# Three of four tile pairs of a down projection by seven products of quarters, in two of four groups of each layer

## The chip, the cores and the metric

The kernel runs on one core of a Trainium2 chip. The metric is the device time of one execution in microseconds (us), as the median of the runs made. TensorE (PE) does the matrix products, VectorE (DVE), ScalarE (ACT) and GpSimd (POOL) prepare its operands and take its results away, and SyncE (SP) issues most of the loads. The kernel is written engine by engine: each engine has one list of instructions that it works off in order, and semaphores hold the lists together.

## The reference

Two layers of a decoder trunk, over 576 rows (64 of the sample, 512 of the prompt), all in fp32. The change touches the last line of a layer only, the MLP:

```python
x = layer_norm(DEEPNORM_ALPHA * x + merged @ w_out, ln1_g, ln1_b)
hdn = jnp.square(jax.nn.relu(x @ w_up))                              # (rows, 4096)
x = layer_norm(DEEPNORM_ALPHA * x + hdn @ w_down, ln2_g, ln2_b)      # (rows, 1024)
```

## The kernel before, in words

**Products.** Activations lie transposed: 1024 features as 8 tiles of 128 partitions, 576 rows along the free axis, in two halves of 288 columns (`COLS[0]`, `COLS[1]`). Every fp32 operand is split into a rounded high part and the low rest, and a product is three matmuls: high by high, high by low, low by high. An output tile (128 features, 576 rows) made plainly by `product` is 8 contraction tiles x 3 x 2 halves = 48 matmuls of 288 columns (L583), so a pair of them is 96.

**Seven products.** A pair of output tiles can be made from quarters, the weight block cut 2x2 (half of the contraction, one of two tiles) and the activations cut 2x2 (half of the contraction, half of the rows). Strassen's scheme in Winograd's form needs seven products of quarters where eight are plain: 7 x 4 contraction tiles x 3 = 84 matmuls (`seven_products`, L1108). In exchange sums have to be made of weight quarters (`weight_sum` on VectorE into PSUM banks `qb`, called `t_sum`, then `seven_high` on ScalarE and `sum_low` on VectorE, while GpSimd makes the low parts of the three unsummed quarters in `raw_low`), and of activation quarters, once for all pairs that use the same activations. The products meet in PSUM banks `gp` and are drained by `keep_part` (ScalarE, to `part`) and `quarter_out` (VectorE).

**The MLP** of a layer goes in four groups `g` of 1024 hidden features. A group is an up projection (8 output tiles, 4 pairs) and the down projection that adds 8 output tiles into the residual `r`. Group 0 is plain. In groups 1, 2 and 3 the up projection goes by seven products, its activation sums `s_hi` and `s_lo` are made once, during group 0's down projection (`row_sums`, `sums_high`, `row_sums_low`). All down projections are plain: `product` waits for a split weight tile in one of four slots (`split_done`) and for its PSUM banks (`pair_free`), `down` on VectorE adds the tile to `r`.

**After a pair `p` of the up projection** VectorE squares the relu in place (`squared`, into `relu` for even `p`, `relu_odd` for odd), ScalarE rounds it to `b_hi`, and the low part `b_lo` is made by GpSimd (`hidden_low`, pairs 0 to 2) or VectorE (pair 3, L2255). `hid_ready` counts these; the first down tile waits for it contraction tile by contraction tile.

**GpSimd at the end of an up projection** has made the low parts for pair 3, waits until the first two products of pair 3 have freed slot 0, and then runs `split_four` (L463 high, L466 low, one 128x1024 tile each), with `hidden_low` of pair 2 between its first and second tile. Loads of weights are issued by SP a half of `stage` (1 MB) at a time, as soon as that half has been split.

The order of the work around the change is fixed by hand: by these lists and the semaphores.

## Time and profile before

| | |
|---|---|
| median of 3 runs | 2133.83 us (2133.41 to 2134.04) |
| the profiled execution, its own time | 2133.78 us |
| its span (first to last instruction) | 2132.0 us |
| PE busy | 2110.7 us, 99% of the span |
| DVE, ACT, POOL busy | 1047.8, 524.8, 1310.8 us (49%, 25%, 61%) |
| granted TensorE clock | 0.998 of full speed |
| share of L583 and L1108 in the chain that ended last | 53% and 13% |

The span is what the profile's views sum up to, the time is about 1.8 us more. PE is busy nearly throughout, so the time is the sum of PE's work plus the gaps in which it waits. Busy time of the other engines costs nothing as long as PE does not wait for it. A matmul's own duration (some 295 ns) overlaps with the next one, so its cost is read from starts or from a row that groups many.

### The profile page before, as it was taken

Reading aid. Unit: us, or ns where it says so; the run is one execution under the profiler, and the core shown is the slowest. Engines: PE = TensorE matmul, PEld = TensorE weight load, DVE = VectorE, ACT = ScalarE, POOL = GpSimd, SP = SyncE. Lnnn points to the kernel's source line nnn. Section 1 sums busy time; section 2 is a strip of 40 time slices with the busy share of each in tenths; the row PEclk is TensorE's granted clock in tenths of the full one; section 3 lists DMA queues with packets and bytes.
Section 4 is the critical chain, followed back from the end, with each engine's and each line's share of the span. In section 5 each row is a group of like instructions: output and inputs, shape, how many; then the busy total and the mean of one; then the engine's idle time right before and its main releaser. Section 6 shows DMA issues by size and latency. Waiting matters only on the chain.

```text
span 2132.0 us, 38066 instructions
## 1 busy us (share of the span) xinstructions
PE 2110.7 (99%) x15716; PEld 2049.1 (96%) x15716; DVE 1047.8 (49%) x1669; ACT 524.8 (25%) x935; POOL 1310.8 (61%) x1549
## 2 busy tenths in 40 slices
PE   8999999999999999999999999999999999999997
PEld 8898999999999999999998989999999999999997
DVE  6156300543378873626781571006424787726257
ACT  4121011031014141414241210210410141514133
POOL 6744558645683947466757346676457748475574
PEclk9999999999999999999999999999999999999999
DMA  5415324234321323222323153332352313222331
GB/s 174 134 54 168 125 84 139 70 110 156 102 99 60 99 80 100 80 83 80 96 72 118 60 172 106 116 122 71 110 178 80 100 59 101 80 80 80 99 100 45
DMA packets 200324, 215.41 MB, mean 101 GB/s; under 512 B 5600, under 2 KB 192992, under 8 KB 200160
## 3 DMA queue, kind: packets, MB, share of 16 engines
q1 hardware_dynamic: 170688, 172.84, 25.3%
q10 hardware_dynamic: 29472, 40.20, 5.5%
q8 instruction: 125, 2.05, 0.4%
q14 instruction: 39, 0.32, 0.0%
HBM read 199.06 MB, written 13.97 MB: 100 GB/s over the span
## 4 chain that ended last, share of the span: by engine, by line
PE 96%; DVE 3%; ACT 0%; ACTq 0%; issue 0%; POOL 0%; DVEq 0%
PE gp L583 53%; PE gp L1108 13%; PE gp L606 9%; PE gp L597 7%; PE qb L686 7%; PE gp L760 3%; PE qb L760 2%; PE gp L950 1%; PE gp L938 1%; PE qb L726 1%; DVE r L2158 1%; DVE x_lo L2064 0%; DVE r L2058 0%; DVE r L2055 0%; DVE m_lo L1666 0%; DVE m_hi L1665 0%
## 5 line engine op out<-in xcount | busy, mean ns | idle before, releaser
L466 POOL TENSOR_TENSOR w_lo<-stage,w_hi 128x256 fp32r<-128x256 f32 x1008 | 816.4, 841 | 91.9 <-ACT w_hi L1202 71.6
L463 POOL TENSOR_SCALAR w_hi<-stage 128x1024 fp32r<-128x1024 f32 x240 | 253.0, 1054 | 500.2 <-PE gp L583 246.3
L583 PE MATMUL gp<-x_hi,w_hi 128*128 128x288 f32 x1408 | 324.5, 295 | 0.0
L583 PE MATMUL gp<-b_hi,w_hi 128*128 128x288 f32 x1408 | 322.2, 296 | 0.0
L583 PE MATMUL gp<-x_hi,w_lo 128*128 128x288 f32 x1408 | 321.6, 293 | 0.0
L583 PE MATMUL gp<-x_lo,w_hi 128*128 128x288 f32 x1408 | 321.5, 293 | 0.0
L583 PE MATMUL gp<-b_lo,w_hi 128*128 128x288 f32 x1408 | 319.2, 293 | 0.0
L583 PE MATMUL gp<-b_hi,w_lo 128*128 128x288 f32 x1408 | 319.2, 293 | 0.0
L583 PEld LDWEIGHTS gp<-x_hi,w_hi 128*128 128x128 f32 x1408 | 232.6, 188 | 2.2 <-issue 2.1
L583 PEld LDWEIGHTS gp<-b_hi,w_hi 128*128 128x128 f32 x1408 | 232.0, 188 | 2.4 <-issue 2.2
L583 PEld LDWEIGHTS gp<-x_lo,w_hi 128*128 128x128 f32 x1408 | 232.7, 188 | 0.6 <-issue 0.5
L583 PEld LDWEIGHTS gp<-b_lo,w_hi 128*128 128x128 f32 x1408 | 231.9, 188 | 1.0 <-issue 1.0
L583 PEld LDWEIGHTS gp<-x_hi,w_lo 128*128 128x128 f32 x1408 | 232.7, 188 | 0.0
L583 PEld LDWEIGHTS gp<-b_hi,w_lo 128*128 128x128 f32 x1408 | 231.9, 188 | 0.0
L498 POOL TENSOR_TENSOR w_lo<-stage,w_hi 128x256 fp32r<-128x256 f32 x144 | 106.3, 764 | 178.3 <-ACT w_hi L1599 178.3
L1189 ACT ACTIVATE gate<-gp,vec 128x576 f32<-128x576 f32 x48 | 35.6, 742 | 350.9 <-PE gp L583 299.1
L597 PE MATMUL gp<-x_hi,w_hi 128*128 128x288 f32 x384 | 118.1, 308 | 0.0
L2170 DVE TENSOR_TENSOR r<-r,gp 128x576 f32<-128x576 f32 x48 | 36.2, 754 | 166.4 <-PE gp L583 166.4
L1108 PE MATMUL gp<-s_hi,w_hi 128*128 128x288 f32 x384 | 113.3, 295 | 0.0
L1108 PE MATMUL gp<-s_lo,w_hi 128*128 128x288 f32 x384 | 113.3, 295 | 0.0
L597 PE MATMUL gp<-x_lo,w_hi 128*128 128x288 f32 x384 | 113.2, 295 | 0.0
L1108 PE MATMUL gp<-s_hi,w_lo 128*128 128x288 f32 x384 | 113.1, 295 | 0.0
(299 smaller groups left out, 4331.2 us busy)
## 6 DMA issues: line engine op xcount, KB each, us to landing
stage<-in_w_in SPq DMA_DIRECT2D x54, 1024.0 KB, 5.4
stage<-in_w_up SPq DMA_DIRECT2D x32, 1024.0 KB, 5.3
stage<-in_w_down SPq DMA_DIRECT2D x32, 1024.0 KB, 5.1
stage<-in_w_in SPq DMA_DIRECT2D x40, 256.0 KB, 4.4
stage<-in_w_ret_out SPq DMA_DIRECT2D x8, 1024.0 KB, 5.1
stage<-in_w_mem_kv SPq DMA_DIRECT2D x8, 1024.0 KB, 5.2
stage<-in_w_out SPq DMA_DIRECT2D x8, 1024.0 KB, 5.1
s_in_c<-in_ret_state ACTq DMA_DIRECT2D x8, 512.0 KB, 5.7
```

What stands on the lines that cost most here:

```text
L463: nc.gpsimd.tensor_scalar(hi, raw, 1.0, 1.0, ALU.mult, ALU.mult).then_inc(hi_done, 1)
L466: ins = nc.gpsimd.tensor_tensor(lo[:, k:k + 2, :], raw[:, k:k + 2, :], hi[:, k:k + 2, :].bitcast(F32), ALU.subtract)
L498: ins = nc.gpsimd.tensor_tensor(lo[:, k:k + 2, :], raw[:, k:k + 2, :], hi[:, k:k + 2, :].bitcast(F32), ALU.subtract)
L583: last = mm(gp[:, 2 * (i % 2) + half, 0:HALF], w[:, i % 4, k * P:(k + 1) * P], x(k, half), start=(k == n == 0), stop=(k == nk - 1 and n == 2))
L597: last = mm(gp[:, 2 * i + half, 0:HALF], w[:, t % 4, k * P:(k + 1) * P], x[:, k, COLS[half]], start=(k == n == 0), stop=(k == KT - 1 and n ...
L606: last = mm(gp[:, j, 0:HALF], w[:, j, k * P:(k + 1) * P], x(k, half), start=(k == n == 0), stop=(k == KT - 1 and n == 2))
L686: return mm(out, lhsT, rhs, start=start, stop=stop, **({"skip_group_check": True} if shared else {}))
L726: return nc.tensor.transpose(out, in_, ident[0:p, 0:p])
L760: last = mm(value_bank(j, t), x, value_rows(w, s, k % 2), start=(k == n == 0), stop=(k == KT - 1 and n == len(terms) - 1))
L1108: last = mm(gp[:, bank, 0:HALF], seven_slot(w, n)[:, k, :], x[k], start=(start and k == m == 0), stop=(k == 3 and m == 2), **({} if start ...
L1189: ins = act_fn(halves(gate[:, i, :]), pair(i % 2), ACT.Sigmoid, bias=vcol(V_BG + br * KT + tile))
L2170: vec_.tensor_tensor(halves(r[:, m, :]), halves(r[:, m, :]), pair(m % 2), ALU.add).then_inc(pair_free[m % 2], 1)
```

## The change

In groups 1 and 2 of both layers, the down projection's output tiles 0 and 1 stay plain, and tiles 2 to 7 are made as three pairs by seven products (`seven_products(g, p, True)`, p = 1, 2, 3), added to `r` in eight steps a pair (`quarter_added`). The weights go by the same functions with `down=True`. The activation quarters are here the hidden features: of each up pair `p`, its two tiles are the two halves of the contraction, and its four sums are contraction tile `p` of the summed activations. They are made pair by pair: three on GpSimd (`hidden_sums`), one on VectorE (`hidden_sum`), into the one buffer `s_raw`, rounded by ScalarE (`hidden_sums_high`), and the low part taken by VectorE (`hidden_sums_low`). `h_split` counts the finished ones, and the next pair's sums wait for it because `s_raw` is reused. Sums of pairs 0 and 1 are made inside the up projection, those of pairs 2 and 3 after it. For room, the sums of pair 3 overwrite a quarter of `x_hi` that is no longer read, and others lie over the table of constants, which ScalarE loads again (1.45 MB, once, at the start of layer 0's group 3). The DVE adds of tiles 0 and 1 become two instructions each in group 2, where the tiles lie in other banks. Group 3 and group 0 stay as they were.

The core of the diff:

```diff
+    def high_sums(k):
+        return x_hi[:, 0:4, COLS[1]] if k == 3 else h_four[:, k, :, :]
+
+    def low_sums(k):
+        if k == 3:
+            return ((0, h_more[:, :, :]), (2, h_end[:, :, :]))
+        return ((0, (h_four[:, 3, :, :], h_sum[:, :, :], x_lo[:, 0:4, COLS[1]])[k]),)
...
-    def seven_free(eng, l, g, p, n):
-        if p == 0:
-            tile_is_done(eng, l, T_FF + 16 * g - 4 + n // 2)
+    def seven_free(eng, l, g, p, n, down=False):
+        if (down and p == 1 and n < 4) or (not down and p == 0 and g == 1):
+            tile_is_done(eng, l, first_tile(g, p, down) - (2 if down else 4) + n // 2)
         else:
-            eng.wait_ge(prod_done, 7 * pair_no(l, g, p - 1) + n + 1)
+            eng.wait_ge(prod_done, 7 * (pair_no(l, g, p, down) - 1) + n + 1)
...
-        def split_four(l, first, rows=(KT, KT), high_made=False, behind=None):
+        def split_four(l, first, rows=(KT, KT), high_made=False, behind=None, slots=RING):
             n = l * TILES + first
-            for s in range(RING):
+            for s in range(slots):
...
+        def hidden_sums(l, g, p):
+            t, no = relu_of(p), hidden_no(l, g, p)
+            (a11, a12), (a21, a22) = ([t[:, i, COLS[h]] for i in range(2)] for h in range(2))
+            pool.wait_ge(act_made, 2 * up_no(l, g, p) + 2)
+            if g == 1 and p == 0:
+                pool.wait_ge(s_split, l * 4 + 4)
+            if no:
+                pool.wait_ge(h_split, no)
+            minus = nc.gpsimd.tensor_tensor
+            minus(s_raw[:, 0, :], a21, a22, ALU.add).then_inc(h_pool, 1)
+            pool.wait_ge(h_pool, 3 * no + 1)
+            minus(s_raw[:, 1, :], s_raw[:, 0, :], a11, ALU.subtract).then_inc(h_pool, 1)
+            pool.wait_ge(h_pool, 3 * no + 2)
+            minus(s_raw[:, 3, :], a12, s_raw[:, 1, :], ALU.subtract).then_inc(h_pool, 1)
+
+        def pair_split(l, g, p, down):
+            pool.wait_ge(raw_split, 3 * pair_no(l, g, p, down) + 3)
+            pool.wait_ge(t_made, 4 * pair_no(l, g, p, down) + 4)
+            pool.sem_inc(hi_done, 2)
+            pool.sem_inc(split_done, 2)
 
...
+                    if p >= 2 and g < 3:
+                        hidden_sums(l, g, p - 2)
+                if g == 3:
+                    split_four(l, T_FF + 16 * g + 8, behind=(g, pair_no(l, g, 3)))
+                    split_four(l, T_FF + 16 * g + 12)
+                    continue
+                split_four(l, T_FF + 16 * g + 8, behind=(g, pair_no(l, g, 3)), slots=2)
+                hidden_sums(l, g, 2)
+                hidden_sums(l, g, 3)
+                for p in range(1, 4):
+                    for i in range(3):
+                        raw_low(l, g, p, i, True)
+                    pair_split(l, g, p, True)
             if not last:
                 split_four(l, TILES, high_made=True)
 
...
-            def seven_products(g, p):
-                q, half_t = pair_no(l, g, p), (T_FF + 16 * g + 2 * p) // 2
-                a, b, c = (0, 3)[p % 2], 2, 1
+            def seven_products(g, p, down=False):
+                q, half_t = pair_no(l, g, p, down), first_tile(g, p, down) // 2
+                a, b, c = other_bank(g, p, down), 2, 1
...
+                if down and p == 1:
+                    pe.wait_ge(h_split, hidden_no(l, g, 3) + 1)
...
+                kept(1, down_added, 8 * d + 1)
...
+                if seven:
+                    for p in range(1, 4):
+                        seven_products(g, p, True)
...
+                    act.wait_ge(t_made, 4 * q + (4 if down and p == 1 else i))
...
+            def hidden_sums_high(g, p):
+                no = hidden_no(l, g, p)
+                act.wait_ge(h_pool, 3 * no + 3)
+                act.wait_ge(h_dve, no + 1)
+                act_fn(high_sums(p), s_raw[:, :, :], ACT.Copy).then_inc(h_high, 1)
...
+                if g == 3 and l < DEPTH - 1:
+                    act.wait_ge(prod_done, 7 * pair_no(l, 2, 3, True) + 7)
+                    act.dma_start(table_sb[:, K_COS:K_DMP], table[:, K_COS:K_DMP]).then_inc(rope_in, 16)
+                    act.dma_start(table_sb[:, K_DMP:K_ALL], table[:, K_DMP:K_ALL]).then_inc(table_in, 16)
...
+                raw_to_bank(g, 1, True)
+                hidden_sums_high(g, 2)
+                hidden_sums_high(g, 3)
+                for n in range(7):
+                    seven_high(g, 1, n, True)
+                for p in range(1, 4):
+                    a, after = other_bank(g, p, True), (g, p + 1, True) if p < 3 else (g + 1, 0, False)
+
+                    def next_high(n):
+                        seven_high(*after[:2], n, after[2])
+
+                    raw_to_bank(*after)
+                    next_high(0)
+                    next_high(1)
+                    keep_down(g, p, 2, 1, 1)
+                    next_high(2)
+                    keep_down(g, p, 3, a, 2)
+                    for n in range(3, 7):
+                        next_high(n)
...
+            def hidden_sum(g, p):
+                t, no = relu_of(p), hidden_no(l, g, p)
+                dve.wait_ge(act_made, 2 * up_no(l, g, p) + 2)
+                if no:
+                    dve.wait_ge(h_split, no)
+                vec_.tensor_tensor(s_raw[:, 2, :], t[:, 0, COLS[0]], t[:, 0, COLS[1]], ALU.subtract).then_inc(h_dve, 1)
+
+            def hidden_sums_low(g, p):
+                no = hidden_no(l, g, p)
+                dve.wait_ge(h_high, no + 1)
+                for first, lo in low_sums(p):
+                    many = slice(first, first + lo.shape[1])
+                    ins = vec_.tensor_tensor(lo, s_raw[:, many, :], high_sums(p)[:, many, :].bitcast(F32), ALU.subtract)
...
+            def quarter_added(g, p, which):
+                q, d, a = pair_no(l, g, p, True), down_no(l, g, p), other_bank(g, p, True)
+                n, parts, column, half, bank = ((1, 0, 0, 0, a), (2, 0, 0, 0, 2), (3, 1, 1, 1, None), (4, 2, 1, 0, None),
+                                                (5, 2, 1, 0, 1), (6, 2, 1, 1, a), (6, 2, 0, 1, a), (7, 2, 0, 1, 2))[which]
+                rows = r[:, 2 * p + column, COLS[half]]
+                dve.wait_ge(prod_done, 7 * q + n)
+                if parts:
+                    dve.wait_ge(down_part, 2 * d + parts)
+                src = part[:, parts, :] if bank is None else gp[:, bank, 0:HALF]
+                vec_.tensor_tensor(rows, rows, src, ALU.add).then_inc(down_added, 1)
+                dve.wait_ge(down_added, 8 * d + which + 1)
+                if which in (4, 7):
+                    dve.sem_inc(pair_free[which // 5], 1)
+
...
+                made(1)
+                quarter_added(g, p, 0)
+                quarter_added(g, p, 1)
+                low(1)
+                made(2)
+                made(3)
+                quarter_added(g, p, 2)
+                low(2)
+                made(4)
+                quarter_added(g, p, 3)
+                quarter_added(g, p, 4)
+                quarter_added(g, p, 5)
+                quarter_added(g, p, 6)
+                low(3)
+                quarter_added(g, p, 7)
+                low(4)
...
+                    if g < 3:
+                        if p >= 2:
+                            hidden_sums_low(g, p - 2)
+                        if p in (0, 2):
+                            hidden_sum(g, p // 2)
...
+                elif g < 3:
+                    hidden_sum(g, 2)
+                    hidden_sums_low(g, 2)
+                    hidden_sum(g, 3)
+                    hidden_sums_low(g, 3)
+                    weight_sum(g, 1, 1, True)
+                    down(g, 0)
+                    weight_sum(g, 1, 2, True)
+                    weight_sum(g, 1, 3, True)
+                    weight_sum(g, 1, 4, True)
+                    down(g, 1)
+                    for i in range(1, 5):
+                        sum_low(g, 1, i, True)
+                    for p in range(1, 4):
+                        down_pair(g, p)
```

What stands in the lists where the end of the up projection meets the down projection of group 1 (group 2 is alike). GpSimd before, from the last low part of a weight quarter of up pair 3 (first row) over the two slots of the first plain tiles:

```order
L498 TENSOR_TENSOR w_lo<-stage,w_hi 128x256
L463 TENSOR_SCALAR w_hi<-stage 128x1024 [waits raw_split,t_made,prod_done,stage_full0]
L466 TENSOR_TENSOR w_lo<-stage,w_hi 128x256 [waits hi_done]
L466 TENSOR_TENSOR w_lo<-stage,w_hi 128x256 x3
L504 TENSOR_TENSOR b_lo<-relu,b_hi 128x576 [waits act_high,prod_done]
L504 TENSOR_TENSOR b_lo<-relu,b_hi 128x576 [waits act_high]
L463 TENSOR_SCALAR w_hi<-stage 128x1024
L466 TENSOR_TENSOR w_lo<-stage,w_hi 128x256 [waits hi_done]
L466 TENSOR_TENSOR w_lo<-stage,w_hi 128x256 x3
```

GpSimd now, at the same place:

```order
L537 TENSOR_TENSOR w_lo<-stage,w_hi 128x256
L555 TENSOR_TENSOR s_raw<-relu_odd 128x288 [waits raw_split,t_made,h_split,act_made]
L557 TENSOR_TENSOR s_raw<-s_raw,relu_odd 128x288 [waits h_pool]
L559 TENSOR_TENSOR s_raw<-relu_odd,s_raw 128x288 [waits h_pool]
L502 TENSOR_SCALAR w_hi<-stage 128x1024 [waits prod_done,stage_full0]
L505 TENSOR_TENSOR w_lo<-stage,w_hi 128x256 [waits hi_done]
L505 TENSOR_TENSOR w_lo<-stage,w_hi 128x256 x3
L543 TENSOR_TENSOR b_lo<-relu,b_hi 128x576 [waits act_high,prod_done]
L543 TENSOR_TENSOR b_lo<-relu,b_hi 128x576 [waits act_high]
L502 TENSOR_SCALAR w_hi<-stage 128x1024
L505 TENSOR_TENSOR w_lo<-stage,w_hi 128x256 [waits hi_done]
L505 TENSOR_TENSOR w_lo<-stage,w_hi 128x256 x3
```

The three sums of up pair 1 (on `relu_odd`) have come in between, and the first of them waits for `h_split`, the low part of pair 0's sums on VectorE. What GpSimd has next is:

```order
L555 TENSOR_TENSOR s_raw<-relu 128x288 [waits h_split,act_made]
L557 TENSOR_TENSOR s_raw<-s_raw,relu 128x288 [waits h_pool]
L559 TENSOR_TENSOR s_raw<-relu,s_raw 128x288 [waits h_pool]
L555 TENSOR_TENSOR s_raw<-relu_odd 128x288 [waits h_split,act_made]
L557 TENSOR_TENSOR s_raw<-s_raw,relu_odd 128x288 [waits h_pool]
L559 TENSOR_TENSOR s_raw<-relu_odd,s_raw 128x288 [waits h_pool]
L537 TENSOR_TENSOR w_lo<-stage,w_hi 128x256 [waits raw_high]
L537 TENSOR_TENSOR w_lo<-stage,w_hi 128x256
```

The sums of up pair 2, those of up pair 3, each waiting for `h_split`, and only then the low parts of the raw weight quarters of down pair 1.

ScalarE before, behind the last rounding of the hidden features to `b_hi`:

```order
L1613 ACTIVATE b_hi<-relu_odd 128x576 [waits act_made] x2
L1592 ACTIVATE qb<-stage 128x512 [waits t_split,stage_full0]
L1599 ACTIVATE w_hi<-stage 128x512 [waits tile_done] x2
L1602 ACTIVATE w_hi<-qb 128x512 [waits t_made,tile_done] x2
L1599 ACTIVATE w_hi<-stage 128x512 [waits tile_done]
```

ScalarE now:

```order
L1720 ACTIVATE b_hi<-relu_odd 128x576 [waits act_made] x2
L1682 ACTIVATE qb<-stage 128x512 [waits t_split,stage_full1]
L1715 ACTIVATE h_four<-s_raw 128x1152 [waits h_dve,h_pool]
L1715 ACTIVATE x_hi<-s_raw 128x4x288 [waits h_dve,h_pool]
L1689 ACTIVATE w_hi<-stage 128x512 [waits tile_done] x2
L1692 ACTIVATE w_hi<-qb 128x512 [waits t_made,tile_done] x2
L1689 ACTIVATE w_hi<-stage 128x512 [waits prod_done]
L1692 ACTIVATE w_hi<-qb 128x512 [waits t_made,prod_done] x2
L1682 ACTIVATE qb<-stage 128x512 [waits t_split,stage_full0]
```

The weight quarters for the seven products that follow (`w_hi<-stage`, the two rows L1689) stand behind both roundings of sums (L1715), which wait for GpSimd's and VectorE's sums.

VectorE before, behind the squaring of up pair 3:

```order
L2229 SCALAR_TENSOR_TENSOR relu_odd<-relu_odd 128x576 [waits quarter_made]
L2255 TENSOR_TENSOR b_lo<-relu_odd,b_hi 128x576 [waits act_high,hid_ready]
L2255 TENSOR_TENSOR b_lo<-relu_odd,b_hi 128x576 [waits act_high]
L2170 TENSOR_TENSOR r<-r,gp 128x576 [waits tile_done] x5
L2196 TENSOR_TENSOR qb<-qb,stage 128x512 [waits b12_in,stage_full0]
```

VectorE now:

```order
L2427 SCALAR_TENSOR_TENSOR relu_odd<-relu_odd 128x576 [waits quarter_made]
L2363 TENSOR_TENSOR h_sum<-s_raw,h_four 128x1152 [waits h_high]
L2458 TENSOR_TENSOR b_lo<-relu_odd,b_hi 128x576 [waits act_high,hid_ready]
L2458 TENSOR_TENSOR b_lo<-relu_odd,b_hi 128x576 [waits act_high]
L2356 TENSOR_TENSOR s_raw<-relu 128x288 [waits h_split,act_made]
L2363 TENSOR_TENSOR x_lo<-s_raw,h_four 128x4x288 [waits h_high]
L2356 TENSOR_TENSOR s_raw<-relu_odd 128x288 [waits h_split,act_made]
L2363 TENSOR_TENSOR h_more<-s_raw,x_hi 128x576 [waits h_high]
L2363 TENSOR_TENSOR h_end<-s_raw,x_hi 128x576
L2335 TENSOR_TENSOR qb<-qb,stage 128x512 [waits b12_in,stage_full1]
L2309 TENSOR_TENSOR r<-r,gp 128x576 [waits tile_done,t_made]
L2337 TENSOR_TENSOR qb<-stage,qb 128x512
```

The low part of pair 1's sums (into `h_sum`) has come ahead of the low parts `b_lo` of pair 3, and the sums of pairs 2 and 3 ahead of the first weight sum (L2335) and of the add that drains tile 0 (L2309).

## Rows read from the trace of the kernel before

**Rows 1.** The page, busy time by engine; the waits list of PE.

```profile
PE 2110.7 (99%) x15716; PEld 2049.1 (96%) x15716; DVE 1047.8 (49%) x1669; ACT 524.8 (25%) x935; POOL 1310.8 (61%) x1549
...
PE gp L606 <- POOL w_lo L547: 7.0, 1, 7.0
PE gp L606 <- DVE x_lo L2064: 1.2, 3, 0.4
```

**Rows 2.** The chain in order of time, MLP of layer 0: start, us, what.

```profile
816.14 50.19 PE gp L583 x384
866.33 44.66 PE gp L1108 x336
910.99 50.19 PE gp L583 x384
```

**Rows 3.** Timeline of POOL around 911: start, us, instruction [idle before].

```profile
903.23 1.05 POOL L463 TENSOR_SCALAR w_hi<-stage 128x1024 fp32r<-128x1024 f32 x1 [4.42 <-PE gp L1108]
904.36 2.83 POOL L466 TENSOR_TENSOR w_lo<-stage,w_hi 128x256 fp32r<-128x256 f32 x4
907.15 2.82 POOL L504 TENSOR_TENSOR b_lo<-relu,b_hi 128x576 fp32r<-128x576 f32 x2
...
911.08 4.81 POOL L466 TENSOR_TENSOR w_lo<-stage,w_hi 128x256 fp32r<-128x256 f32 x4
...
917.00 2.83 POOL L466 TENSOR_TENSOR w_lo<-stage,w_hi 128x256 fp32r<-128x256 f32 x4
```

**Rows 4.** Timeline of DVE around 911.

```profile
901.80 0.69 DVE L2209 TENSOR_TENSOR w_lo<-qb,w_hi 128x512 fp32r<-128x512 f32 x1
...
912.11 0.76 DVE L2229 SCALAR_TENSOR_TENSOR relu_odd<-relu_odd 128x576 f32<-128x576 f32 x1
912.78 2.51 DVE L2255 TENSOR_TENSOR b_lo<-relu_odd,b_hi 128x576 fp32r<-128x576 f32 x2
917.42 0.76 DVE L2170 TENSOR_TENSOR r<-r,gp 128x576 f32<-128x576 f32 x1 [2.12 <-PE gp L583]
```

**Rows 5.** Timeline of ACT, up pair 2 of the same group.

```profile
893.46 0.41 ACT L1608 ACTIVATE part<-gp 128x288 f32<-128x288 f32 x1 [0.96 <-PE gp L1108]
893.77 0.59 ACT L1602 ACTIVATE w_hi<-qb 128x512 fp32r<-128x512 f32 x1
...
896.66 0.64 ACT L1599 ACTIVATE w_hi<-stage 128x512 fp32r<-128x512 f32 x1 [0.21 <-PE gp L1108]
```

**Rows 6.** One tile's instructions: sums of activations, durations in ns min/median/max.

```profile
L2179 DVE TENSOR_TENSOR s_raw<-x_sum x8: 457/667/880, 731.2 to 1824.1; 128x288 f32<-128x288 f32 x8
...
L1585 ACT ACTIVATE s_hi<-s_raw x8: 1167/1170/1174, 734.9 to 1825.9; 128x1152 fp32r<-128x1152 f32 x8
...
L2186 DVE TENSOR_TENSOR s_lo<-s_raw,s_hi x8: 1349/1416/1724, 736.1 to 1827.7; 128x1152 fp32r<-128x1152 f32 x8
```

**Rows 7.** Timeline of DVE, up pair 2, weight sums and low parts.

```profile
894.47 0.69 DVE L2209 TENSOR_TENSOR w_lo<-qb,w_hi 128x512 fp32r<-128x512 f32 x1 [1.97 <-ACT w_hi L1602]
895.07 0.69 DVE L2198 TENSOR_TENSOR qb<-stage,qb 128x512 f32<-128x512 f32 x1
895.79 0.70 DVE L2200 TENSOR_TENSOR qb<-stage,qb 128x512 f32<-128x512 f32 x1
896.55 0.69 DVE L2209 TENSOR_TENSOR w_lo<-qb,w_hi 128x512 fp32r<-128x512 f32 x1
897.16 0.69 DVE L2202 TENSOR_TENSOR qb<-stage,qb 128x512 f32<-128x512 f32 x1
```

**Rows 8.** Timeline of PE after its first wait; the page, one load of weights.

```profile
7.38 0.44 PE L606 MATMUL gp<-x_lo,w_hi 128*128 128x288 f32 x1
7.62 0.44 PE L606 MATMUL gp<-x_hi,w_lo 128*128 128x288 f32 x1
...
12.55 0.30 PE L606 MATMUL gp<-x_hi,w_lo 128*128 128x288 f32 x1
...
stage<-in_w_down SPq DMA_DIRECT2D x32, 1024.0 KB, 5.1
```

225 lines of the change are left out of this document (144 added, 81 removed).

## The prediction

> **What bounds the kernel now.** I read the page first. PE is busy for 2110.7 of 2132.0 us, and its list of waits holds one long one, 7.0 us at the start, and then short ones of 0.4 us at most, none of them in the MLP groups [rows 1]. So the time is the number of matmuls times their pace, plus gaps. The chain in order of time then gives the pace of both kinds of product: 384 matmuls of a plain down projection take 50.19 us, 0.1307 us each, and 336 of an up projection by seven products 44.66 us, 0.1329 us each [rows 2]. The seven-product form costs 0.002 us more a matmul and nothing else there, because all its sums are ready in time. The timelines of the other engines around the end of an up projection show how much earlier than needed they are, and this is where the change puts its work.
>
> **What it removes.** A pair of tiles costs 96 x 0.1307 = 12.55 us plainly and 84 x 0.1329 = 11.17 us by seven products, 1.38 us less. There are 3 pairs in 2 groups in 2 layers, 12 in all: 16.6 us. If everything added were hidden, the time would be 2133.8 - 16.6 = 2117.2.
>
> **What it adds, at the end of each up projection.** I follow group 2 of layer 0, whose up projection ends on PE at E = 910.99 [rows 2]. The sums of the hidden features of pairs 2 and 3 can only be made after it, while PE has two plain tiles to do, 12.55 us, until 923.5. Unit costs:
> - A GpSimd sum of 128x288. The neighbours are 128x256 at 2.83 / 4 = 0.71 and 128x576 at 2.82 / 2 = 1.41 [rows 3]; it lies close to the first, 0.78. Handing over to its own next instruction costs 0.08 (904.28 to 904.36) [rows 3]. Three sums that wait for each other: 2.6.
> - ScalarE's rounding of 128x1152: 1.17 [rows 6], and 0.1 to hand over (894.36 to 894.47) [rows 5, 7].
> - VectorE's low part of 128x1152: 1.35, its shortest, since nothing contends there [rows 6], and 0.1; that of pair 3 comes in two pieces, 1.55 with the handover.
>
> The schedule by these:
> 1. The sums of pair 1 on GpSimd wait for the low part of pair 0's sums. VectorE does that behind the row that ended at 902.49 [rows 4]. A rounding of 1.17 us is now in ScalarE's list ahead of weight roundings, I let 0.4 of it come through, and add 1.4: 904.3. GpSimd's sums end at 906.9, where it used to begin with slot 0 at 903.23 [rows 3]: 3.7 us late.
> 2. Slot 0 takes 3.96 (903.23 to 907.19) [rows 3]: ready at 910.9, just in time for PE at 911.0.
> 3. The two `hidden_low` take 2.82 [rows 3], and 0.7 more because VectorE's low part of pair 1's sums (behind the squaring that ends at 912.87 [rows 4]) runs beside them: 914.4.
> 4. `b_lo` of pair 3 on VectorE waits for that and takes 2.51 [rows 4]: 916.9. Tile 0's seventh contraction tile is due at 911.0 + 36 x 0.1307 = 915.7, so PE waits 1.2 us, and ends tile 0 at 918.5.
> 5. Slot 1: 1.05 and 0.08, then 4.81 if it runs wholly beside `b_lo`, 2.83 if alone [rows 3]. I take 4.4, mostly beside it: 919.9 (before: 911.08 + 4.81 = 915.9). Tile 1 starts then, instead of at 917.3, and ends at 926.2.
> 6. Behind slot 1 comes the chain that decides. GpSimd's sums of pair 2 to 922.5, ScalarE 923.8, VectorE 925.2, GpSimd's sums of pair 3 (they share `s_raw`) 927.8, ScalarE 929.1, VectorE 930.7. Queued behind it on VectorE are the first weight sum, 0.72 (895.07 to 895.79) [rows 7], and the add that frees tile 0's banks, 0.76 [rows 4]: 932.2. Queued behind it on ScalarE are the roundings of the raw quarters, whose low parts are then on GpSimd: 929.1 + 0.64 [rows 5] + 0.1 + 1.42 = 931.3. The first of the seven products of down pair 1 needs both: 932.2 instead of 923.5, 8.7 us late.
> 7. Its second product needs tile 1's banks. The add that frees them stands behind three more weight sums: 932.2 + 3 x 0.72 + 0.76 = 935.1, due 933.8: 1.3 us.
> 8. Its fourth needs the first add of the pair, which stands behind four weight roundings, the third low part (0.7), the copy to the bank (0.6), the weight sum of the next pair and itself: 934.3 + 4 x 0.56 + 0.7 + 0.7 + 0.7 + 0.6 = 939.3, due 938.3: 1.0 us.
>
> Together 11.0 us for each group, and 44.0 for the four, since the same lists run in all of them.
>
> **What it adds to each later pair.** VectorE now has four weight sums, four low parts and eight adds a pair, 8 x 0.69 + 8 x 0.45 = 9.1 of 11.2 us. Seen from the end of the third product, the next pair's low part starts 1.0 later (893.46 to 894.47) [rows 5, 7]; then 0.60, 0.72, 0.76, an add 0.49, 0.61, 0.72, four adds 1.96, 0.60 and the add that frees the bank 0.45 [rows 7]: 7.9, where five products are 8.0 less the 0.2 of the end of a matmul. So PE waits some 0.1 to 0.3 us; I take 0.25 for each of 12 pairs, 3.0. The bounds are 0 and, if every low part and add meets GpSimd, 1.0.
>
> **Costs taken as nothing.** In the up projection ScalarE, VectorE and GpSimd have idle time enough, and the add of pair 3 that now waits for `h_pool` at 906.9 is needed by the seventh product only, at 909.2. Reloading the table is 1.45 MB against 1 MB in 5.1 us [rows 8], so 7.5 us of the queues beside one weight load that is needed some 11 us later; without that cover it would be 2 to 3 us, once. GpSimd loses six of eight plain tiles a group and has time to spare afterwards.
>
> **Sum.** 2133.78 (the profiled execution, the median is 2133.83) - 16.6 + 44.0 + 3.0 = 2164.2 us, 1.4% slower. The bounds: with sums at 0.71, slot 1 alone at 2.83, nothing coming through in steps 1 and 3 and no wait in later pairs, 3 us a group less and 3 less for the pairs: 2149. With 4.81 in step 5, GpSimd's sums lengthened by a third where VectorE is at work, and 1.0 a pair: about 2180.
>
> **A rule on step 3.** The rows show four GpSimd subtractions at 4.81 beside VectorE's `b_lo`, and at 2.83 without it [rows 3]: 2.0 more for 2.51 of VectorE's work. The Trainium skill (SBUF — State Buffer, Who interferes with whom) says that a VectorE operation with two SBUF inputs and a GpSimd operation exclude each other for the whole instruction. By it the low part of pair 1's sums would hold GpSimd off for all of its 1.35 us and not for 0.7, which makes the estimate 2167.
>
> **Rivals.**
> - *The clock falls in the gap.* After its 7.0 us wait at the start, PE's matmuls begin 0.24 us apart (the 1.2 GHz level) and are back to full pace by 12.55 [rows 1, 8]: about 5.4 us slow, 2.4 us lost. My schedule leaves PE idle for 6.0 us in each group (926.2 to 932.2), and nothing in between 0.4 and 7.0 is in the trace. Most of the loss would lie under the waits of steps 7 and 8, which are 2.3 us. If it does not, 4 x 2.4 is added: 2174. The Trainium skill (TensorE: Matmul & The Clock Gate, What's actually happening) says that an idle PE is throttled to half its clock and that only activity releases it, which is for this rival.
> - *VectorE becomes the bound in all pairs.* If each add takes 0.6 instead of 0.49 because it reads `r` and `part` beside GpSimd, eight of them make 0.9 us a pair, 12 pairs give 10.8 and not 3: 2172.
> - *The sums fit behind the two plain tiles.* Then it is faster. The place is step 6, and the price of being late is what decides: 16.6 / 4 = 4.15 us a group is the break-even, and I find 11.0. GpSimd, ScalarE and VectorE would have to do their 21 us between E and 932.2 in 14 or less. Against it: every link has a measured neighbour, and no link has slack to give. Fully hidden it gives 2117; half of the lateness gone, 2142, is still slower.
>
> **How the numbers follow.** My schedule with its spread (2155 to 2172): 0.66. The clock as priced (about 2174): 0.10. VectorE as the bound, or longer contention (2172 to 2182): 0.10. A shorter chain, still slower (2140 to 2155): 0.09. About even: 0.01. Faster: 0.04. Within 0.2%, 4 us, a measurement of this kernel can hardly tell a difference. The predicted time is the first case's, 2164. The range of 8 in 10 leaves out the cases below 2149 and above 2178.
>
> **What would show it.** PE's waits in the profile after should hold four waits of 5 to 7 us before the first L1108-like product of the down projection, with VectorE's add to `r` (or GpSimd's low part) as releaser, and shorter ones before tile 1, before the second and before the fourth product. GpSimd's sums of pair 1 should end some 4 us before E, its slot 1 some 9 us after E, and the last low part of the sums (`h_end`) about 20 us after E. The stretches of seven products should otherwise run at 11.2 to 11.5 us a pair. The prediction is wrong if `h_end` is written before E + 14, or if GpSimd's sums of 288 columns take far from 0.78 us.

## The result and the profile after

The changed kernel takes 2179.99 us (median of 4 runs, 2179.23 to 2183.85), the kernel before 2133.62 (4 runs, 2133.35 to 2134.04). The ratio is 1.0222, 95% interval 1.0209 to 1.0234: 2.2% slower, 46.4 us. The prediction was 2164, with a range up to 2178. The sign and the place are right; the size is 16 us too small. If everything added were hidden the time would be 2117, so the added work costs 63 us and not 47.

The page after, busy time by engine, beside [rows 1], and the list of PE's waits (total us, times, longest):

```profile
PE 2117.0 (97%) x15572; PEld 2046.1 (94%) x15572; DVE 1182.6 (54%) x1877; ACT 605.1 (28%) x1071; POOL 1319.2 (61%) x1549
```

```profile
PE gp L1187 <- DVE r L2307: 12.3, 2, 6.2
PE gp L1187 <- DVE r L2309: 10.7, 2, 5.4
PE gp L652 <- DVE b_lo L2458: 8.3, 4, 2.1
...
PE gp L1187 <- DVEq L2397: 5.1, 12, 0.4
PE gp L652 <- POOL b_lo L543: 1.4, 4, 0.4
```

PE has 144 matmuls fewer, as meant. L1187 is the product of quarters (L1108 before), L652 the plain one. New are four waits of 5.3 to 6.2 us for the add to `r` (the first of the seven products of down pair 1), four of 2.1 us for `b_lo` in the plain tile 0, and 12 small ones, one for each later pair. These rows hold 37.8 us of the 63. The rest lies in shorter pauses between matmuls, and in matmuls at a lower clock; whether these cost time is tested below.

The chain in order of time, group 2 of layer 0, whose up projection now ends on PE at E = 922.90 (the end of its last matmul, as 910.99 is in [rows 2] for the kernel before):

```profile
915.82 1.09 POOL s_raw L555
...
935.05 1.18 ACT h_four L1715
...
936.25 1.37 DVE x_lo L2363
...
937.76 1.09 POOL s_raw L555
...
940.61 1.17 ACT x_hi L1715
...
942.48 1.28 DVE h_end L2363
...
944.40 0.83 DVE r L2307 x2
...
945.37 13.65 PE gp L1187 x84
```

Where before there was one piece of 384 matmuls, GpSimd, ScalarE and VectorE now carry the chain by turns for 30 us, in the order of steps 1 to 6. Between the first two rows shown stand slot 0, `hidden_low`, slot 1 and the sums of pair 2, which the timeline below shows. The seven products then start 22.5 us after E.

Timelines of the two engines that meet there, POOL first, then DVE, beside [rows 3, 4]:

```profile
918.63 1.05 POOL L502 TENSOR_SCALAR w_hi<-stage 128x1024 fp32r<-128x1024 f32 x1
919.77 2.83 POOL L505 TENSOR_TENSOR w_lo<-stage,w_hi 128x256 fp32r<-128x256 f32 x4
922.56 3.84 POOL L543 TENSOR_TENSOR b_lo<-relu,b_hi 128x576 fp32r<-128x576 f32 x2
926.36 2.15 POOL L502 TENSOR_SCALAR w_hi<-stage 128x1024 fp32r<-128x1024 f32 x1
928.60 3.91 POOL L505 TENSOR_TENSOR w_lo<-stage,w_hi 128x256 fp32r<-128x256 f32 x4
932.47 0.80 POOL L555 TENSOR_TENSOR s_raw<-relu 128x288 f32<-128x288 f32 x1
```

```profile
923.72 1.40 DVE L2427 SCALAR_TENSOR_TENSOR relu_odd<-relu_odd 128x576 f32<-128x576 f32 x1
925.04 2.57 DVE L2363 TENSOR_TENSOR h_sum<-s_raw,h_four 128x1152 fp32r<-128x1152 f32 x1
927.53 2.78 DVE L2458 TENSOR_TENSOR b_lo<-relu_odd,b_hi 128x576 fp32r<-128x576 f32 x2
930.24 0.98 DVE L2356 TENSOR_TENSOR s_raw<-relu 128x288 f32<-128x288 f32 x1
936.25 1.36 DVE L2363 TENSOR_TENSOR x_lo<-s_raw,h_four 128x1152 fp32r<-128x1152 f32 x1 [5.03 <-ACT h_four L1715]
```

Every row shown that starts between 922.56 and 931 is longer than the same row elsewhere. A low part of 128x1152 takes 2.57 us where it meets GpSimd and 1.36 eleven us later, when GpSimd is idle. The two `b_lo` of GpSimd take 3.84 instead of 2.82 [rows 3], the squaring 1.40 instead of 0.76 [rows 4], the sum of one quarter (L2356) 0.98 instead of 0.46, the subtractions of slot 1 3.91 instead of 2.83, and the rounding of slot 1 on GpSimd 2.15, where that of slot 0 took 1.05. The last is a surprise: it has one input only. The rule behind step 3 (the Trainium skill, SBUF — State Buffer, Who interferes with whom) says that a VectorE instruction with two SBUF inputs contends with any GpSimd instruction that reads SBUF. The trace agrees with it, also for the rounding (2.15 against 1.05) and for the squaring. SBUF is the on-chip memory that holds these operands; "the port" stands below for the place where the two meet on the way to it.

That the two exclude each other for a whole instruction, as the prediction has it, the same section of the Trainium skill states of VectorE's two-port modes; for these instructions the rows show it. In the run "Which low part goes first" below, the same rounding starts 0.06 us ahead of VectorE's `b_lo`:

```profile
927.28 1.05 POOL L502 TENSOR_SCALAR w_hi<-stage 128x1024 fp32r<-128x1024 f32 x1
927.34 1.59 DVE L2458 TENSOR_TENSOR b_lo<-relu_odd,b_hi 128x576 fp32r<-128x576 f32 x1 [1.32 <-POOL b_lo L543]
```

There the rounding takes its 1.05, and it is the `b_lo` that takes 1.59, where a low part of that size takes 0.76 alone. In the changed kernel the rounding starts at 926.36, in the middle of VectorE's low part, which ends at 927.61: 1.25 us of it still to come and then 1.05 of its own are about the 2.15. So neither instruction is slowed. Whichever comes second waits for the end of the other, and its row holds that wait. An estimate from the same rows elsewhere fits: alone they take 6.7 us on GpSimd and 4.0 on VectorE, 10.7 together, and the stretch from 922.56 to 932.51 lasted 9.95.

### The profile page after: what moved, and what is told of

Read it like the earlier page. It is cut to its first block, busy times and chain, and to the rows that moved or that the text cites. A ratio compares the mean times of both kernels' runs of the same rounds, so it can differ in the third digit from the quotient of the medians.

```text
span 2178.8 us, 38500 instructions
## 1 busy us (share of the span) xinstructions
PE 2117.0 (97%) x15572; PEld 2046.1 (94%) x15572; DVE 1182.6 (54%) x1877; ACT 605.1 (28%) x1071; POOL 1319.2 (61%) x1549
## 4 chain that ended last, share of the span: by engine, by line
PE 88%; DVE 5%; POOL 4%; issue 2%; ACT 1%; DMA 0%; DVEq 0%; POOLq 0%; ACTq 0%
PE gp L652 42%; PE gp L1187 15%; PE gp L675 9%; PE gp L666 7%; PE qb L755 7%; PE gp L829 3%; PE qb L829 2%; POOL w_lo L505 1%; PE gp L1019 1%; PE gp L1007 1%; PE qb L795 1%; DVE r L2394 1%; POOL b_lo L543 1%; DVE r L2293 1%; POOL w_hi L502 1%
## 5 line engine op out<-in xcount | busy, mean ns | idle before, releaser
L505 POOL TENSOR_TENSOR w_lo<-stage,w_hi 128x256 fp32r<-128x256 f32 x912 | 744.6, 847 | 90.0 <-ACT w_hi L1292 72.0
L502 POOL TENSOR_SCALAR w_hi<-stage 128x1024 fp32r<-128x1024 f32 x216 | 231.2, 1070 | 479.7 <-PE gp L652 243.8
L652 PE MATMUL gp<-x_hi,w_hi 128*128 128x288 f32 x1408 | 324.8, 296 | 0.0
L652 PE MATMUL gp<-x_hi,w_lo 128*128 128x288 f32 x1408 | 321.9, 293 | 0.0
L652 PE MATMUL gp<-x_lo,w_hi 128*128 128x288 f32 x1408 | 321.8, 293 | 0.0
L537 POOL TENSOR_TENSOR w_lo<-stage,w_hi 128x256 fp32r<-128x256 f32 x216 | 160.1, 764 | 203.5 <-ACT w_hi L1689 203.2
L652 PE MATMUL gp<-b_hi,w_hi 128*128 128x288 f32 x1024 | 238.9, 300 | 10.3 <-DVE b_lo L2458 8.3
L652 PEld LDWEIGHTS gp<-x_hi,w_hi 128*128 128x128 f32 x1408 | 232.9, 188 | 2.2 <-issue 2.1
L652 PE MATMUL gp<-b_hi,w_lo 128*128 128x288 f32 x1024 | 234.3, 295 | 0.0
L652 PE MATMUL gp<-b_lo,w_hi 128*128 128x288 f32 x1024 | 234.3, 295 | 0.0
L652 PEld LDWEIGHTS gp<-x_lo,w_hi 128*128 128x128 f32 x1408 | 233.0, 188 | 0.6 <-issue 0.5
L652 PEld LDWEIGHTS gp<-x_hi,w_lo 128*128 128x128 f32 x1408 | 232.9, 188 | 0.0
L652 PEld LDWEIGHTS gp<-b_hi,w_hi 128*128 128x128 f32 x1024 | 170.5, 190 | 15.2 <-DVE b_lo L2458 9.2
L652 PEld LDWEIGHTS gp<-b_lo,w_hi 128*128 128x128 f32 x1024 | 170.4, 189 | 1.0 <-issue 1.0
L652 PEld LDWEIGHTS gp<-b_hi,w_lo 128*128 128x128 f32 x1024 | 170.3, 189 | 0.0
L2348 DVE TENSOR_TENSOR w_lo<-qb,w_hi 128x512 fp32r<-128x512 f32 x144 | 98.5, 689 | 60.6 <-ACT w_hi L1692 56.9
L1187 PE MATMUL gp<-s_hi,w_hi 128*128 128x288 f32 x384 | 113.6, 296 | 0.0
L1187 PE MATMUL gp<-s_lo,w_hi 128*128 128x288 f32 x384 | 113.4, 295 | 0.0
L1187 PE MATMUL gp<-s_hi,w_lo 128*128 128x288 f32 x384 | 113.2, 295 | 0.0
```

The costliest lines, as they stand in the source:

```text
L502: nc.gpsimd.tensor_scalar(hi, raw, 1.0, 1.0, ALU.mult, ALU.mult).then_inc(hi_done, 1)
L505: ins = nc.gpsimd.tensor_tensor(lo[:, k:k + 2, :], raw[:, k:k + 2, :], hi[:, k:k + 2, :].bitcast(F32), ALU.subtract)
L537: ins = nc.gpsimd.tensor_tensor(lo[:, k:k + 2, :], raw[:, k:k + 2, :], hi[:, k:k + 2, :].bitcast(F32), ALU.subtract)
L652: last = mm(gp[:, bank, 0:HALF], w[:, i % 4, k * P:(k + 1) * P], x(k, half), start=(k == n == 0), stop=(k == nk - 1 and n == 2))
L1187: last = mm(gp[:, bank, 0:HALF], seven_slot(w, n)[:, k, :], x[k], start=(start and k == m == 0), stop=(k == 3 and m == 2), **({} if start ...
L2348: vec_.tensor_tensor(seven_slot(w_lo, n), t_sum(i - 1), seven_slot(w_hi, n).bitcast(F32), ALU.subtract).then_inc(t_split, 1)
```

## The experiments

My theory from this profile was: (a) the late sums, of pairs 2 and 3, cost what steps 6 to 8 say; (b) the low parts and sums that meet at the port cost more than I had charged; (c) the later pairs cost more, by the order of VectorE's list. The rival to (a) and (c) was the clock, which fell. E below is always the end of the up projection in the run in question.

### Without the late sums

```diff
 # GpSimd, ScalarE and VectorE: no sums of pairs 2 and 3
-                hidden_sums(l, g, 2)
-                hidden_sums(l, g, 3)
...
-                return [[high_sums(k)[:, i, :] for k in range(4)], [low_sum(k, i) for k in range(4)]]
+                return [[high_sums(k % 2)[:, i, :] for k in range(4)], [low_sum(k % 2, i) for k in range(4)]]
```

> Leaves out the sums of hidden features of up pairs 2 and 3 (three on GpSimd, one on VectorE, rounding on ScalarE, low part on VectorE); the products read the sums of pairs 0 and 1 in their place, so the output is not the reference's. My theory, the chain of these sums behind slot 1 is what PE waits for before the first, second and fourth product of down pair 1 (6.3 + 2.4 us a group in the trace after): these waits go, 4 x 8.7 = 35 us less than the changed kernel, about 2145 us. Rival, start-up of the seven products: the weight sums, roundings and adds behind the two plain tiles take as long by themselves: PE still waits more than 3 us before or in down pair 1, 2165 us or more.

2147.09 us, ratio 1.0069 (1.0052 to 1.0086), 32.9 less than the change. The first of the seven products of down pair 1 starts 0.14 us after tile 1's last matmul did, so without a pause. Theory (a) holds. The list of PE's waits shows that tile 0 waits as before, and eight of the later pairs do:

```profile
PE gp L650 <- DVE b_lo L2454: 8.3, 4, 2.1
...
PE gp L1185 <- DVEq L2393: 3.5, 8, 0.4
```

### No sums of the hidden features at all

```diff
+                return [[x[:, 2 * k + i % 2, COLS[i // 2]] for k in range(4)] for x in (b_hi, b_lo)]
 # and hidden_sums, hidden_sums_high, hidden_sum, hidden_sums_low are not called
```

> Leaves out all sums of the hidden features, of pairs 0 to 3 (the products of the down pairs read quarters of the hidden features in their place, as many matmuls); weight sums, low parts, adds and order stay. It splits what was left of the loss without the late sums, 30 us above the ideal of 2117. My theory: of it the 3.5 us a group that tile 0 takes too long and the 0.3 to 0.9 us of the up projection come from the sums of pairs 0 and 1, the 2.4 us a group of the later pairs do not. So about 2133.5 - 16.6 + 4 x 2.4 + 1 = 2127 to 2129 us, tiles 0 and 1 at 6.3 us each, later pairs at 12.0. Rival: the weight sums and adds of the down pairs alone delay the end of the up projection too, so that it is 2134 or more.

2127.88 us, ratio 0.9975 (0.9965 to 0.9984), as expected and not the rival's 2134. The chain in order of time, where the up projection ends (908.69) and the two plain tiles follow:

```profile
865.38 43.31 PE gp L1183 x324
908.69 12.80 PE gp L648 x96
```

The plain tiles take 12.80 us and nothing waits ahead of them. This run and the one before split the loss of 63 us: late sums 2180.0 - 2147.1 = 32.9, early sums 2147.1 - 2127.9 = 19.2, the seven-product form itself 2127.9 - 2117.2 = 10.7. By the starts of the matmuls, the early sums delay the plain tiles by 3.3 to 4.4 us a group (15.4 in all) and the up projection by 0.9 (3.6 in all).

### The order in the later pairs

```diff
-                low(1)
                 made(2)
+                low(1)
                 made(3)
 # ScalarE's first rounding of a sum may then start when the second sum is made
-                    act.wait_ge(t_made, 4 * q + (4 if down and p == 1 else i))
+                    act.wait_ge(t_made, 4 * q + (4 if down and p == 1 else 2 if early else i))
```

> Only the order of VectorE in a down pair is changed: the second weight sum of the next pair comes ahead of the first low part, into the 1.0 us in which VectorE waits for ScalarE. My theory, each later pair is held by the loop third product, ScalarE, VectorE's list, freed bank, second product (12.03 us a pair in the trace after, 11.17 by PE alone): 0.6 to 0.7 us less at each of 12 places, 8 us less, about 2172 us. Rival, VectorE's adds are held by GpSimd at the SBUF port or by their number, so that filling an idle spot gives nothing: within 2 us of the changed kernel.

2174.49 us, ratio 1.0193 (1.0176 to 1.0210): 5.5 less, and most of the later pairs go from 12.03 to 11.35 us (down pair 2 of group 2 to 11.87 only). Theory (c) holds, with less than the 8 us expected. The timeline of DVE in the changed kernel, for the end of down pair 1, shows why they are late:

```profile
953.66 0.69 DVE L2348 TENSOR_TENSOR w_lo<-qb,w_hi 128x512 fp32r<-128x512 f32 x1 [0.99 <-ACT w_hi L1692]
954.26 0.68 DVE L2337 TENSOR_TENSOR qb<-stage,qb 128x512 f32<-128x512 f32 x1
...
955.71 0.46 DVE L2394 TENSOR_TENSOR r<-r,part 128x288 f32<-128x288 f32 x1
...
957.53 0.78 DVE L2394 TENSOR_TENSOR r<-r,part 128x288 f32<-128x288 f32 x1
958.35 0.46 DVE L2394 TENSOR_TENSOR r<-r,gp 128x288 f32<-128x288 f32 x1
959.02 0.94 DVE L2394 TENSOR_TENSOR r<-r,gp 128x288 f32<-128x288 f32 x2 [0.21 <-PE gp L1187]
...
960.61 0.44 DVE L2394 TENSOR_TENSOR r<-r,gp 128x288 f32<-128x288 f32 x1
```

VectorE is without work for 0.99 us ahead of the first low part, since it waits for ScalarE's rounding while a weight sum could be made. From there it works on until the add at 960.61, with one pause of 0.21. That add frees a bank for the second product of the next pair, whose first matmul starts at 961.26, 0.6 us late. The same edit was then made on the two reduced kernels:

> As the run without the sums of pairs 2 and 3 (2147.1 us), with VectorE's second weight sum ahead of the low part of the first. My theory: 2141 to 2143 us, the two parts add up. Rival: the order gives less than 2 us here.

> As the run without any sums of the hidden features, and with VectorE's second weight sum of the next pair ahead of the low part of the first. My theory: the order is then worth what it was worth before, 5.5 us, since it acts in the later pairs alone: 2122 to 2124 us. Rival: with GpSimd free of sums the later pairs are shorter anyway and it is worth less than 2 us.

2143.39 us (ratio 1.0047, 1.0030 to 1.0064) and 2125.61 us (0.9961, 0.9947 to 0.9975): the order gives 3.7 and 2.3 us. The first nearly fits my theory; the second lies outside both forecasts, nearer the rival's, and is not clear of noise (the runs of the two kernels overlap, 2123.66 to 2129.03 and 2125.72 to 2129.30). There PE's 0.4 us waits for VectorE in the later pairs are down from 8 to 4 (3.4 to 1.7 us), but down pairs 1 and 2 got longer (11.60 to 11.76 and 11.48 to 11.86 us).

### The clock

The changed kernel's windows around the gaps, columns as named (PEclk is the granted clock, 1.00 being 2.4 GHz):

```profile
core 0: us, PE busy (x) PEld busy (x) DVE busy (x) ACT busy (x) POOL busy (x), PEclk, DMA share, GB/s
816.00:831.00 15.00, 12.59 (x82) 12.12 (x81) 9.79 (x9) 3.03 (x4) 12.59 (x11) 0.89 0.21 71
838.00:844.00 6.00, 4.87 (x20) 4.90 (x21) 5.67 (x10) 2.58 (x5) 2.72 (x5) 0.50 0.00 0
...
944.00:950.00 6.00, 4.63 (x19) 4.64 (x20) 5.70 (x11) 2.58 (x5) 2.65 (x5) 0.50 0.00 1
```

PE is idle for 5.3 to 6.2 us (in group 2 from 939.2 on), and from 943.5, still in the gap, the clock is at the 1.2 GHz level for 6.8 us. The window 838 to 844 is the same place in group 1. There the clock is low for about 3.4 us within tile 0 as well, hence the 0.89 of the first window. So the rival's mechanism took place. Whether it costs time, this run tells: 42 matmuls that nothing uses run in the gap.

```diff
+                    for i in range(FILLER):
+                        fill = mm(qb[:, 1, 0:HALF], w_hi[:, 1, 0:P], b_hi[:, i % KT, COLS[0]], start=True, stop=True)
+                    fill.then_inc(filler_done, 1)
                     for p in range(1, 4):
                         seven_products(g, p, True)
...
+                    dve.wait_ge(filler_done, l * 2 + g)
                     weight_sum(g, 1, 2, True)
```

> 42 matmuls that nothing reads are put on PE behind the second plain tile of each group with a seven-product down projection (some 5.6 us at full pace), so that PE is not idle in the gap of 6.3 us before down pair 1. My theory, the half clock after the gap lies nearly wholly under the waits for freed banks in down pair 1: at most 1 us a group is won, 2176 to 2180 us. Rival, the half clock costs what the slow matmuls cost (about 5 us at half pace in each of four groups, and 3.4 us in two of the first plain tiles): 10 us less, about 2170 us.

2179.94 us, ratio 1.0220 (1.0203 to 1.0237), the time of the changed kernel, with a mean clock of 0.996 and not 0.990. Its windows of the same stretch:

```profile
938.00:944.00 6.00, 6.00 (x47) 6.00 (x46) 3.24 (x5) 2.21 (x3) 4.12 (x6) 1.00 0.00 0
944.00:950.00 6.00, 4.39 (x34) 4.19 (x33) 5.28 (x10) 2.82 (x6) 2.13 (x3) 1.00 0.00 1
```

At full clock down pair 1 takes as long as before (13.4 to 13.9 us): PE waits there for VectorE's adds at either clock. But the test is not quite clean. In two of the four groups the matmuls put in hold up VectorE's second weight sum by some 0.5 us:

```profile
944.61 0.69 DVE L2342 TENSOR_TENSOR qb<-stage,qb 128x512 f32<-128x512 f32 x1 [0.45 <-PE qb L1241]
```

Down pair 2 takes 11.5 us instead of 12.0, 2.1 us in all, and by the starts of the matmuls the profiled execution is 1.8 us shorter in these groups than that of the changed kernel, which the medians do not show. The drops of 3.4 us in tile 0 stay in two groups. So the clock behind the gap costs nothing that the medians show, and by the profiles some 2 to 3 us of the 63 (an estimate: the 1.8 and the two waits), and the rival, at 10 us, is excluded. The Trainium skill (TensorE: Matmul & The Clock Gate, What's actually happening) says that an idle PE is throttled and that activity releases it. The trace agrees on that (0.50, then 1.00), but it does not follow that the time changes by what the slow matmuls take.

### Which low part goes first

```diff
 # VectorE: the low parts of pair 1's sums behind b_lo of pair 3, not ahead of it
-                        if p >= 2:
-                            hidden_sums_low(g, p - 2)
+                        if p == 2:
+                            hidden_sums_low(g, 0)
...
+                if g < 3:
+                    hidden_sums_low(g, 1)
```

> VectorE makes the low parts of up pair 3's hidden features first and the low part of pair 1's sums behind them, the reverse of the changed kernel. My theory, this low part (2.57 us beside GpSimd) delays tile 0's seventh contraction tile by 2.4 us and, through the SBUF port, GpSimd's slot 1: tile 0 waits about 1.5 us less and slot 1 comes 0.5 to 1 us earlier, which is what the chain behind it passes on: 2 to 4 us less, about 2177 us. Rival, the port conflict is only moved from hidden_low to slot 1: no difference in the time, though tile 0 ends earlier.

2180.63 us, ratio 1.0219 (1.0202 to 1.0236): no difference, as the rival said. Tile 1 starts at E + 9.7 as before, because slot 1 is ready no sooner: its rounding takes 1.05 and its subtractions 5.01, where it was 2.15 and 3.91. The meeting at the port is moved and not taken away.

In another order on GpSimd both `hidden_low` of pair 2 come first, then the sums of pair 1, then slots 0 and 1 together.

> Only GpSimd's order is changed: the two low parts of up pair 2's hidden features come ahead of pair 1's sums, into the 5.2 us in which GpSimd waits for the low part of pair 0's sums, and no longer between slot 0 and slot 1. Nothing is left out. My theory, everything from slot 1 to the first product of down pair 1 is one chain, so 3.8 us taken out ahead of it arrive at its end: slot 1 is ready some 6 us after the end of the up projection and not 9.8, the first product of down pair 1 starts 3 to 3.8 us earlier, 4 x 3.5 = 14 us less, about 2166 us. Rival, PE is held after the up projection by VectorE's list (low part of pair 1's sums, low parts of pair 3, drains): no more than 3 us less.

2178.58 us, ratio 1.0208 (1.0191 to 1.0225): 1.4 us less and not 14, and that is hardly clear of noise. The timeline of POOL and the list of waits:

```profile
914.01 2.36 POOL L543 TENSOR_TENSOR b_lo<-relu,b_hi 128x576 fp32r<-128x576 f32 x1 [1.41 <-ACT b_hi L1723]
...
920.22 3.90 POOL L505 TENSOR_TENSOR w_lo<-stage,w_hi 128x256 fp32r<-128x256 f32 x4
```

```profile
PE gp L655 <- POOL w_lo L505: 10.1, 4, 2.5
PE gp L1190 <- DVE r L2310: 9.1, 2, 4.7
```

Work that I had taken from behind E met VectorE ahead of E instead. One `hidden_low` took 2.36 us instead of 1.41, and slot 0, alone at 2.83 in the changed kernel, 3.90. Tile 0 now waits for slot 0, 2.5 us a group, where it had waited for `b_lo`.

### The sums on VectorE

GpSimd has the longest part of the chain, so VectorE makes the sums of pairs 1 to 3 itself (four instructions a pair), and the weight sums, adds and low parts are interleaved with them. The low part of pair 1's sums moves into up pair 3, and ScalarE rounds the first two raw weight quarters ahead of pair 3's sums; what each of these moves gives is not separated.

```diff
+            def hidden_sums_here(g, p):
+                minus(s_raw[:, 0, :], a21, a22, ALU.add).then_inc(h_pool, 1)
+                minus(s_raw[:, 2, :], a11, a21, ALU.subtract).then_inc(h_dve, 1)
...
+                minus(s_raw[:, 1, :], s_raw[:, 0, :], a11, ALU.subtract).then_inc(h_pool, 1)
...
+                minus(s_raw[:, 3, :], a12, s_raw[:, 1, :], ALU.subtract).then_inc(h_pool, 1)
```

> The sums of up pairs 1, 2 and 3 are made on VectorE, four in a row, so GpSimd has no sum in front of slot 0 or behind slot 1, and ScalarE rounds the first two raw weight quarters of down pair 1 ahead of pair 3's sums. Nothing is left out. My theory, the order and the hand-overs of GpSimd's sums make the lateness, not their number: by 0.46 us a sum the last low part is there some 15 us after the end of the up projection and not 21, slot 1 as early as before the change; what stays is a wait of about 2 us for tile 1's banks, 1 for the fourth product and 2.4 a group in the later pairs: some 6 us a group, 2117 + 24 = about 2142 us. Rival, VectorE is too loaded for them (9 of 11.2 us a pair already) and becomes the bound in the up projection: up pairs over 12 us, 2165 us or more.

2154.31 us, ratio 1.0097 (1.0080 to 1.0114): 25.7 less, 12 short of what was expected. In group 2 the gap ahead of down pair 1 fell from 6.5 to 1.9 us (start to start) and tile 0 from 9.8 to 7.7. The next run has VectorE's order of the later pairs too, and in VectorE's list the add that frees tile 1's banks and the first two adds of down pair 1 come earlier.

> The same, with the order of the run that filled VectorE's idle spot (worth 5.5 us there), the add that frees tile 1's banks ahead of the last low part, and the first two adds of down pair 1 ahead of its last two low parts. Nothing is left out. My theory: each of the listed waits is a place in VectorE's list, so 1.5 us in entering and 0.7 us in the later pairs of each group remain besides a short wait in tile 0: 2122 to 2128 us, faster than the kernel before the change. Rival, VectorE's own load sets the pace behind the up projection whatever the order: no more than the 5.5 us less than the run with the sums on VectorE alone, and slower than before the change.

2149.18 us, ratio 1.0074 (1.0057 to 1.0090), 5.1 less than the run above and over 20 above the 2122 to 2128 expected. The rival, that the order gives no more than its 5.5 us, is right. The timeline of DVE behind the up projection shows what the expected numbers left out:

```profile
922.48 0.99 DVE L2365 TENSOR_TENSOR s_raw<-relu 128x288 f32<-128x288 f32 x1
923.39 0.99 DVE L2366 TENSOR_TENSOR s_raw<-relu 128x288 f32<-128x288 f32 x1
924.30 0.44 DVE L2368 TENSOR_TENSOR s_raw<-s_raw,relu 128x288 f32<-128x288 f32 x1
924.78 0.46 DVE L2370 TENSOR_TENSOR s_raw<-relu,s_raw 128x288 f32<-128x288 f32 x1
```

A sum takes 0.99 us beside GpSimd's slot and 0.45 without it. Of the 12 such sums in this group's timeline 10 take between 0.80 and 1.11.

The last of these runs puts slots 0 and 1 on GpSimd behind `hidden_low` as well, ScalarE's copies of down pair 1 ahead of its roundings for down pair 2, ScalarE's rounding of sums in the up projection later, and the low part of pair 1's sums behind `b_lo`.

> Sums of pairs 1 to 3 on VectorE as before, GpSimd's low parts of up pair 2 ahead of slot 0, ScalarE's rounding of sums behind the fourth kept part, the low part of pair 1's sums behind b_lo, the adds that free both plain tiles' banks as early as they can be, ScalarE keeping the parts of down pair 1 first. Nothing is left out. My theory, with each late row moved behind work that PE does not wait for: tile 1 on time, about 1 us of waits in down pair 1, 1 us in the later pairs and 0.3 us in the up projection of each group: 2117 + 10 = 2127 us, faster than the kernel before the change. Rival, the port between VectorE and GpSimd doubles VectorE's sums again and VectorE stays the bound behind the up projection: 2137 us or more, slower than before.

2154.68 us, ratio 1.0100 (1.0083 to 1.0116). This missed its expectation by 28 us and is worse than the run before; its rival, 2137 or more, is right. Tiles 0 and 1 are now on time and the first of the seven products starts right behind them, but down pair 1 takes 16.4 to 17.1 us, and the list of PE's waits names VectorE throughout:

```profile
PE gp L1189 <- DVEq L2421: 8.1, 5, 1.9
...
PE gp L1189 <- DVE r L2318: 3.8, 2, 1.9
...
PE gp L1189 <- DVE w_lo L2359: 2.8, 4, 0.8
```

## Why the prediction was right in sign and wrong in size

The measured 2180.0 lies above the range's end of 2178. Three terms were too small: the contention of steps 3 and 4, put at 0.7 us and on GpSimd alone; the up projection, put at nothing; and the later pairs, put at 0.25 us each. The late chain of steps 6 to 8, which decides the sign, held. Term by term:

- **What it removes**: 16.6 us, some 0.9 too much. The 144 matmuls are gone. But 12.55 us is the mean of all four plain pairs; by the starts of the matmuls in the kernel before, tiles 0 and 1, which stay, take 12.75 and each of the three pairs replaced 12.48. Twelve times 12.48 less 11.17 is 15.7. No run isolates it.
- **Step 1**: sums of pair 1 end 4.2 us ahead of E, 4.1 predicted. A sum of 288 columns takes 0.80 us (1.08 where VectorE's sum runs beside it) and 0.07 to hand over, against 0.78 and 0.08.
- **Step 2**: slot 0 is ready at 922.6, E - 0.3, where E - 0.1 was predicted.
- **Steps 3 and 4 failed in size.** I charged 0.7 us of contention, on GpSimd alone. `hidden_low` takes 3.84 (3.52 predicted), and VectorE's low part of pair 1's sums 2.57 (1.35 taken). So `b_lo` starts 4.6 us after E and not 3.4, is itself 2.78, and is done at E + 7.4, where E + 5.9 was predicted. PE waits 2.1 us for it and 0.35 for GpSimd's, not 1.2. Charging the low part whole, which gives the prediction's 2167, would still have charged one engine only.
- **Step 5**: slot 1 is ready at E + 9.6, not 8.9. It takes 6.1 us, 0.6 more than predicted.
- **Step 6**: the links are as predicted (sums 2.6 and 2.8, ScalarE 1.17, VectorE 1.36), and the first product starts 22.5 us after E instead of 21.2, nearly all of it inherited from step 5 and a last low part of two pieces (1.96 instead of 1.55).
- **Steps 7 and 8**: down pair 1 takes 13.65, 2.5 us more than it should, against 2.3 predicted.
- **Costs taken as nothing: wrong for the up projection.** With the sums of pairs 0 and 1, up pair 2 takes 11.73 us and up pair 3 11.51, where both take 11.17 in the run without any sums. That is 0.9 us in each of four groups of the run without the late sums (in one group of the changed kernel only 0.3). Both pauses lie before a pair's second product, which waits for VectorE's add that frees its bank. In pair 3 the chain leads back to ScalarE's rounding of 1.17 us, which stands ahead of a weight rounding (906.94 in group 2). In pair 2 it is another meeting at the port, GpSimd's sums of pair 0 with the squaring ahead of that add, 1.32 us instead of 0.76 (group 1 of layer 0, below); ScalarE's rounding comes only at 800.74, 5 us after the pause. In the one group where the squaring takes 0.76, pair 2 takes 11.17.

```profile
792.80 0.80 POOL L555 TENSOR_TENSOR s_raw<-relu 128x288 f32<-128x288 f32 x1 [0.35 <-POOL w_lo L537]
793.68 1.21 POOL L557 TENSOR_TENSOR s_raw<-s_raw,relu 128x288 f32<-128x288 f32 x1
792.90 1.32 DVE L2427 SCALAR_TENSOR_TENSOR relu_odd<-relu_odd 128x576 f32<-128x576 f32 x1
```

- **What it adds to each later pair: the term that failed most, relative to its size.** 0.25 a pair was predicted, 0.7 to 0.9 measured. VectorE's list from the first low part to the add that frees the bank takes 7.39 us (953.66 to 961.05) and not 6.91. One add of `part` takes 0.78 beside GpSimd instead of 0.46, and behind the add that frees the first bank (it ends at 958.81) both VectorE's next add and PE's next matmul start 0.2 us later, at 959.0; the same 0.2 passes from the second freeing add's end to PE's matmul (961.05 to 961.26). Little of it depends on the sums of the hidden features: with none at all, down pairs 1 to 3 and the up pair behind them take 11.6, 11.5, 12.0 and 11.9 us, 2.3 more a group than four times 11.17.

The runs give the account by the prediction's own terms, in us:

```text
                                  predicted   measured, by
up projection                         0         3.6   matmul starts, no sums / no late sums
plain tiles 0 and 1                  10.8      15.4   matmul starts, same
late sums (steps 6 to 8)             33.2      32.9   2180.0 - 2147.1
later pairs and the seven form        3.0      10.7   2127.9 - 2117.2
sum                                  47.0      62.6
```

The first two lines of the measured column make 19.0, of the 19.2 that the medians give. The plain tiles' 10.8 is tile 1's end 2.7 us late in each of four groups (926.2 against 923.5), the late sums' 33.2 the remaining 8.3. So the term that decides the sign was right to 1%, and that closely by luck: by the starts of the matmuls, the gap and down pair 1 hold 31.2 us of it, and down pair 2 another 2.1, for which steps 6 to 8 have no term. The others were too small: 10.8 against 19.0, and 3.0 against 10.7. Of the 10.7, 9.3 are the down pairs and the up pair behind them, and 0.9 is the saving that was counted too high. Of the rivals, the clock fell and cost next to nothing; "VectorE becomes the bound in all pairs" was half right, 9.3 us against its 10.8, but for the order of VectorE's list and the 0.2 us behind the freeing adds as well as for slower adds; "the sums fit" is excluded.

What is shown is that the sums cost what they do, that the clock costs 2 to 3 us at most, and that reordering moves the cost. That the two engines wait for each other at the port is read from durations, 2.57 against 1.36 and 2.15 against 1.05. No run removed the meeting while keeping both lists, so how much of the 15.4 us is the meeting and how much the longer lists stays open.

No version with the full computation came below the kernel before: the best, sums on VectorE in the new order, is at 2149.2. Even without any sums the gain is 5.3 us, and with the new order 7.6, of the 16.6 that the matmuls promise.

## What to carry to other kernels

When a product is replaced by a cheaper one that needs sums of its inputs, ask first what the form costs with its sums left out: here that run was 0.25% faster than before, so no schedule of the sums alone could give more than that, or 0.4% with a better order of the rest. Where instructions of VectorE and GpSimd meet on SBUF operands, plan them one behind the other: whichever comes second waits for the end of the first, and its whole list is late by that. Look at every instruction of the two lists. When a reordering is expected to help, write down for the moved work what it will meet at its new place: two reorderings here gained 1.4 and 0 us where 14 and 2 to 4 were expected, and a third lost 5.5 where 22 were.

## What the hardware showed that was not expected

- GpSimd's rounding with a single SBUF input takes 2.15 us where VectorE's low part with two inputs is under way, and 1.05 without it. It takes 1.05 also where it comes first by 0.06 us, and then VectorE's instruction takes 1.59 instead of 0.76.
- TensorE at the 1.2 GHz level for 6.8 us around the end of each gap cost nothing that the medians show (2179.94 against 2179.99 us), since its products were waiting for VectorE at either clock.
- Where VectorE waits for its own add and then raises a semaphore in an instruction of its own, 0.2 us pass before its next add (958.81 to 959.02). The profile names PE for this wait, but the product that the add needs had ended at 957.40. Adds without such an instruction follow each other after 0.04.
